# Recurrence gates as 64-row products, products of zeros at the start, a sixth gate product ahead

**Profile.** How to read it: one execution, slowest core, us unless ns; L and a number is a source line. 1 busy time by engine, 2 the same in 40 slices (tenths; PEclk the granted TensorE clock), 3 DMA queues, 4 the chain that set the end, 5 groups by cost and what they waited for, 6 DMA issues and landing times.

```text
span 1935.2 us, 28012 instructions
## 1 busy us (share of the span) xinstructions
PE 1858.1 (96%) x10328; PEld 1466.9 (76%) x10328; DVE 1129.1 (58%) x1649; ACT 653.6 (34%) x1139; POOL 1522.7 (79%) x1047
## 2 busy tenths in 40 slices
PE   7998899999999999998999999999899999989997
PEld 5776568888888877665788888888777777768785
DVE  5677865574366456788546415767746667640242
ACT  5255653110011133666421001123356665730112
POOL 8983249898888898621898878989999998778994
PEclk9999999999999999999999999999999999999999
DMA  5241013343344223300234433532223333223231
GB/s 195 88 153 34 23 41 110 120 141 98 98 131 131 87 77 116 104 23 13 77 102 140 119 96 109 150 117 82 66 83 89 99 90 94 81 66 98 88 98 44
DMA packets 68689, 182.53 MB, mean 94 GB/s; under 512 B 23888, under 2 KB 24144, under 8 KB 68432
## 3 DMA queue, kind: packets, MB, share of 16 engines
q1 hardware_dynamic: 60480, 154.48, 26.2%
q10 hardware_dynamic: 8080, 26.32, 4.3%
HBM read 178.67 MB, written 2.10 MB: 93 GB/s over the span
## 4 chain that ended last, share of the span: by engine, by line
PE 76%; DVE 10%; POOL 7%; issue 4%; ACT 3%; DMA 0%; ACTq 0%; POOLq 0%; DVEq 0%
PE PS L438 23%; PE PS L441 22%; PE PS L442 22%; POOL w_lo L2287 3%; POOL w_hi L2281 3%; DVE work L1847 2%; PE PS L970 1%; DVE PS L1798 1%; PE PS L724 1%; PE PS L564 1%; PE PS L889 1%; PE PS L670 1%; DVE work L1620 1%; PE PS L926 1%; ACT proj L1092 1%
## 5 line engine op out<-in xcount | busy, mean ns | idle before, releaser
L2287 POOL TENSOR_TENSOR w_lo<-raw,w_hi 128x256 fp32r<-128x256 f32 (+2 forms) x608 | 787.6, 1295 | 48.9
L2281 POOL TENSOR_SCALAR w_hi<-raw 128x512 fp32r<-128x512 f32 x240 | 396.8, 1653 | 225.5 <-PE PS L438 215.0
L438 PE MATMUL PS<-a_hi,w_hi 128*128 128x512 f32 x1168 | 465.6, 399 | 18.4 <-POOL w_lo L2287 13.2
L441 PE MATMUL PS<-a_lo,w_hi 128*128 128x512 f32 x1168 | 456.9, 391 | 0.0
L442 PE MATMUL PS<-a_hi,w_lo 128*128 128x512 f32 x1168 | 456.7, 391 | 0.0
L2283 POOL TENSOR_TENSOR w_hi<-raw,const 128x1024 fp32r<-128x1024 f32 (+1 forms) x192 | 338.2, 1762 | 110.9 <-PE PS L438 100.2
L438 PEld LDWEIGHTS PS<-a_hi,w_hi 128*128 128x128 f32 x1168 | 220.1, 188 | 74.5 <-issue 18.0
L442 PEld LDWEIGHTS PS<-a_hi,w_lo 128*128 128x128 f32 x1168 | 220.3, 189 | 46.6
L441 PEld LDWEIGHTS PS<-a_lo,w_hi 128*128 128x128 f32 x1168 | 220.5, 189 | 44.3 <-issue 0.7
L438 PE MATMUL PS<-b_hi,w_hi 128*128 128x512 f32 x552 | 224.3, 406 | 9.0 <-POOL w_lo L2287 5.4
L441 PE MATMUL PS<-b_lo,w_hi 128*128 128x512 f32 x552 | 216.7, 393 | 0.0
(11 more groups left out here) (333 smaller groups left out, 2666.3 us busy)
## 6 DMA issues: line engine op xcount, KB each, us to landing
raw<-weights SPq DMA_DIRECT2D x278, 512.0 KB, 3.5
work<-mod_w ACTq DMA_DIRECT2D x24, 512.0 KB, 3.5
work<-cmp_w ACTq DMA_DIRECT2D x4, 1024.0 KB, 7.2
proj<-cmp_w ACTq DMA_DIRECT2D x4, 1024.0 KB, 5.6
bias<-rpb SPq DMA_DIRECT2D x256, 12.0 KB
rgw<-rgw ACTq DMA_DIRECT2D x8, 256.0 KB, 2.7
out<-xc SPq DMA_DIRECT2D x8, 256.0 KB, 2.6
const<-const SPq DMA_DIRECT2D x1, 1436.5 KB, 15.2
```

The costliest lines, as they stand in the source:

```text
L438: ins = nc.tensor.matmul(out, wh, hi, start=start, stop=False)
L441: nc.tensor.matmul(out, wh, lo, start=False, stop=False)
L2281: G.tensor_scalar(w_hi[:, r, k, :], raw[:, r, k, :], 1.0, None, ALU.mult).then_inc(pool_chain, 1)
L2287: ins = G.tensor_tensor(w_lo[:, r, k, :], raw[:, r, k, :], w_hi[:, r, k, :].bitcast(F32), ALU.subtract)
```

**Old kernel.**

| what | value |
|---|---|
| median of 3 runs | 1937.87 us (1935.64 to 1938.0) |
| the profiled execution | 1936.97 us, its span 1935.2 us |
| PE busy | 1858.1 us (96%) |
| PEld (weight load) busy | 1466.9 us (76%) |
| POOL (GpSimd) busy | 1522.7 us (79%) |
| DVE (VectorE) busy | 1129.1 us (58%) |
| ACT (ScalarE) busy | 653.6 us (34%) |
| mean granted TensorE clock | 0.987 |

**Computes.**

```python
def block_diag(x, w, b):
    xr = x.reshape(B, S, A_BLOCKS, A_BW)                 # A_BW = 64
    return jnp.einsum('bshi,hij->bshj', xr, w).reshape(B, S, C) + b

def rg_lru(x, w_r, b_r, w_i, b_i, lam, reverse):
    r = jax.nn.sigmoid(block_diag(x, w_r, b_r))
    i = jax.nn.sigmoid(block_diag(x, w_i, b_i))
    log_a = -RG_C * r * jax.nn.softplus(-lam)
    a = jnp.exp(log_a)
    u = jnp.sqrt(-jnp.expm1(2.0 * log_a)) * (i * x)
    _, h = lax.associative_scan(_lin_combine, (a, u), axis=1, reverse=reverse)
    return h
...
    y_a = ((h_fwd + h_bwd) * jax.nn.silu(za)) @ w_pa
    y_b = (neighbourhood_attention(q, k, v, rpb) * jax.nn.silu(zb)) @ w_pb
    merged = jax.nn.sigmoid(ga) * y_a + jax.nn.sigmoid(gb) * y_b
    x = x + gate * (merged @ w_o)
```

**Patch.** The recurrence's gate weights, once four 128x128 blocks with zeros off the diagonal, are held as 64-row halves with both gates of a head side by side: a product takes 64 rows of weights and of input, and its result has one gate on the lower 64 partitions and the other on the upper. ScalarE takes each result in two sigmoids of 64 partitions. At the start 34 products of zeros run before the first weights. Six merging-gate products run ahead instead of five, over banks 0, 1, 7 and 4. In the first block the squares of layer 0 come after all scaled copies, the normalisation's ScalarE work moves behind the compressor's copy, the rotation of compressed keys moves from CK1 to CV1, and the half swap of kwn moves from q3 to NK.

```diff
-AHEAD = 5
+AHEAD = 6
+GATE_BANKS = (0, 1, 0, 1, 7, 4)
+GATE_TURN = (0, 1, 7, 4)
+LOW_FROM = 11
-SWAP_AT = {"L5": "kc", "q1": "vc", "q2": "ksl", "q3": "kwn"}
+SWAP_AT = {"L5": "kc", "q1": "vc", "q2": "ksl", "NK": "kwn"}
+WARM = 34
-        rgw = sb("rgw", [P, 4, P])
+        rgw = sb("rgw", [P, 4 * HD])
...
+            pe.wait_ge(zero_ok.sem, zero_ok.seen_by("pe"))
+            for n in range(WARM):
+                nc.tensor.matmul(PS[:, 7, :], proj_r[:, T["gate"], 0:P], proj_r[:, T["gate"], :], start=True, stop=True)
             pe.wait_ge(head_in, 16)
...
                         ins.then_inc(filling((l, "kc2"))[0], 1)
+                    elif name == "CV1":
                         pe.wait_ge(*emptying((l, "kc2")))
                         one((l, "kc2rot"), c_("rot"), kc0[:, :], cols=2 * NC)
...
                     elif p >= 0 and part == "za":
                         near_values(2 * p + 1)
+                        if t == KT:
+                            gemm(("gate", AHEAD - 1), gate_bank(AHEAD - 1), b_hi, b_lo)
...
-                    for m in range(4):
-                        if claim(("rg", t, m), (7, 4, 5, 2)[m]):
-                            pe.wait_ge(*room(("rg", t, m)))
-                        ins = nc.tensor.matmul(PS[:, uses[("rg", t, m)][0], :], rgw[:, m, :], xc[:, t, :],
-                                               start=True, stop=True)
-                        ins.then_inc(filling(("rg", t, m))[0], 1)
+                    for d in range(2):
+                        for h in range(2):
+                            key = ("rg", t, d, h)
+                            if claim(key, (7, 4, 5, 2)[2 * d + h]):
+                                pe.wait_ge(*room(key))
+                        for h in range(2):
+                            key = ("rg", t, d, h)
+                            r = slice(HD * h, HD * h + HD)
+                            ins = nc.tensor.matmul(PS[:, uses[key][0], :], rgw[r, d * P:(d + 1) * P], xc[r, t, :],
+                                                   start=True, stop=True)
+                            ins.then_inc(filling(key)[0], 1)
...
-                    elif name == "Nh":
-                        for t in range(2):
-                            act.wait_ge(*filling((l, "hn", t)))
...
+                    if name == "CK1":
+                        for t in range(2):
+                            act.wait_ge(*filling((l, "hn", t)))
...
-                    for m in range(4):
-                        col = VEC["b_gate"][0] + m * KT + t
-                        act.wait_ge(*filling(("rg", t, m)))
-                        A(rg[:, m, :], PS[:, uses[("rg", t, m)][0], :], ACT.Sigmoid, bias=vec[:, col:col + 1])\
-                            .then_inc(emptied(("rg", t, m)), 1)
-                        act.wait_ge(*emptying(("rg", t, m)))
+                    for d in range(2):
+                        for h in range(2):
+                            key = ("rg", t, d, h)
+                            act.wait_ge(*filling(key))
+                            to = slice(HD * h, HD * h + HD)
+                            for g in range(2):
+                                m = 2 * d + g
+                                col = VEC["b_gate"][0] + m * KT + t
+                                ins = A(rg[to, m, :], PS[HD * g:HD * g + HD, uses[key][0], :], ACT.Sigmoid,
+                                        bias=vec[to, col:col + 1])
+                                if g == 0:
+                                    ins.then_inc(act_chain.sem, 1)
+                                    act.wait_ge(act_chain.sem, act_chain.raised())
+                            ins.then_inc(emptied(key), 1)
+                            act.wait_ge(*emptying(key))
...
+            V.memset(proj[:, T["gate"], :], 0.0).then_inc(dve_chain.sem, 1)
+            dve.wait_ge(dve_chain.sem, dve_chain.raised())
+            CP(proj_r[:, T["gate"], :], proj[:, T["gate"], :]).then_inc(zero_ok.sem, 1)
```

More of the change, by code:

```diff
@@ L262, in rotated, with gate_bank @@
             return keys[:, int(name == "kwn"), 1, :]
+        def gate_bank(n):
+            return GATE_BANKS[n] if n < AHEAD else GATE_TURN[(n - AHEAD) % 4]
         def c_(name):
@@ L371, in build @@
         eps_ok = Signal("eps_ok")
+        zero_ok = Signal("zero_ok")
         blocks_ok = Signal("blocks_ok")
@@ L941, in _ @@
                         gb += 1
[L942 to L947, removed]
+                    else:
+                        gemm(("gate", place_), gate_bank(place_), b_hi, b_lo, within=second)
                     if p >= 0 and part == "q":
@@ L960, in _ @@
                         near_values(2 * p + 1)
+                        if t == KT:
+                            gemm(("gate", AHEAD - 1), gate_bank(AHEAD - 1), b_hi, b_lo)
                 if t < KT:
-                    pe.wait_ge(rgw_in, 16 * (t + 1))
+                    pe.wait_ge(rgw_in, 32 * (t + 1))
                     if t == 0:
                         pe.wait_ge(conv_ok.sem, conv_ok.seen_by("pe", KT))
-                    for m in range(4):
-                        if claim(("rg", t, m), (7, 4, 5, 2)[m]):
-                            pe.wait_ge(*room(("rg", t, m)))
-                        ins = nc.tensor.matmul(PS[:, uses[("rg", t, m)][0], :], rgw[:, m, :], xc[:, t, :],
-                                               start=True, stop=True)
-                        ins.then_inc(filling(("rg", t, m))[0], 1)
+                    for d in range(2):
[9 more added lines that the diff above has]
+                            ins.then_inc(filling(key)[0], 1)
             for n in range(2 * KT):
@@ L977, in _ @@
                 if n + AHEAD < 2 * KT:
-                    gemm(("gate", n + AHEAD), gb % 2, b_hi, b_lo)
-                    gb += 1
+                    gemm(("gate", n + AHEAD), gate_bank(n + AHEAD), b_hi, b_lo)
             for m in range(KT):
@@ L1067, in _ @@
                     act.wait_ge(h_hi.sem, h_hi.raised())
-                    if l == 0:
+                    if l:
+                        square(k)
+                if l == 0:
+                    for k in range(KT):
                         A(work[:, k, :], x[:, k, :], ACT.Square).then_inc(squares.sem, 1)
                         act.wait_ge(squares.sem, squares.raised())
-                    else:
-                        square(k)
                 inverse_rms((l, "ss"), D)
@@ L1237, in _ @@
                             act.wait_ge(*emptying(key))
+                    if name == "CK1":
+                        for t in range(2):
+                            act.wait_ge(*filling((l, "hn", t)))
+                            A(sq[:, t, :], PS[:, uses[(l, "hn", t)][0], :], ACT.Ln, scale=1.0 / GDV, bias=epst[:, 0:1])\
+                                .then_inc(emptied((l, "hn", t)), 1)
+                            act.wait_ge(*emptying((l, "hn", t)))
+                        for t in range(2):
+                            A(sq[:, t, :], sq[:, t, :], ACT.Exp, scale=-0.5).then_inc(rms_ok.sem, 1)
+                            act.wait_ge(rms_ok.sem, rms_ok.raised())
                     if name == "NK":
@@ L1352, in _, with load_gates @@
                         act.wait_ge(h_hi.sem, h_hi.raised())
+            def load_gates(t):
+                for h in range(2):
+                    r = slice(HD * h, HD * h + HD)
+                    act.dma_start(rgw[r, :].rearrange("p (m c) -> p m c", c=HD), a_rgw[t][r, :, r]).then_inc(rgw_in, 16)
             act.wait_ge(gain_ok.sem, gain_ok.seen_by("act"))
@@ L1370, in _ @@
             act.wait_ge(to_dve.sem, to_dve.raised())
-            act.dma_start(rgw[:, :, :], a_rgw[0]).then_inc(rgw_in, 16)
+            load_gates(0)
             for k in range(KT):
@@ L1472, in _ @@
                     act.wait_ge(*emptying(("za", t)))
-                    for m in range(4):
-                        col = VEC["b_gate"][0] + m * KT + t
-                        act.wait_ge(*filling(("rg", t, m)))
-                        A(rg[:, m, :], PS[:, uses[("rg", t, m)][0], :], ACT.Sigmoid, bias=vec[:, col:col + 1])\
-                            .then_inc(emptied(("rg", t, m)), 1)
-                        act.wait_ge(*emptying(("rg", t, m)))
+                    for d in range(2):
+                        for h in range(2):
+                            key = ("rg", t, d, h)
[11 more added lines that the diff above has]
+                            act.wait_ge(*emptying(key))
                     if t + 1 < KT:
-                        act.dma_start(rgw[:, :, :], a_rgw[t + 1]).then_inc(rgw_in, 16)
+                        load_gates(t + 1)
                     for d in range(2):
@@ L1495, in _ @@
                 merging_gate(n)
-                if n == KT + AHEAD - 2:
+                if n == KT + 2:
                     act.wait_ge(*filling(("prod", KT - 1)))
@@ L1526, in _ @@
             TT, TS, STT, CP = V.tensor_tensor, V.tensor_scalar, V.scalar_tensor_tensor, V.tensor_copy
```

(10 more changed lines are left out.)

**Predicted.** TensorE was taken to bound nearly all of the kernel, with ScalarE and VectorE close in the recurrence. +11 - 4.6 - 1.7 - 6 = -1, plus clock losses of 0 to 15 us, likeliest +1: 1939 us, range 1922 to 1955.

**Effect.** Change in run time: +0.78%.

| | median (lowest to highest) | ratio to before, 95% interval |
|---|---|---|
| kernel before | 1937.93 us | |
| changed kernel | 1952.09 us (1950.86 to 1954.14) | 1.0078 [1.0063, 1.0093] |

The account below looks back on a forecast made before the run.

Parts of the forecast that it names:

- The main cause: In the recurrence, sigmoids doubled from four to eight take 5.7 us, not 2.86, freeing the attention scores' bank 2.86 us later.
- Seven tiles cost 1.6 us more each: +11 us: Recurrence turns: 1.1 us overrun at the scores' bank plus 0.5 us for delayed exponentials, over seven tiles.
- The clock: If TensorE's pauses in the recurrence lower the clock, losses of 0 to 15 us come on top of the sum.
- About 1.9 us a tile: Recurrence's gate products of 64 rows run side by side at half of 3.70 us; 15 us of work over eight tiles.
- The compressor's copy: Placed ahead of the normalisation, it was to remove a wait: -4.6 us.
- the rotation: Placed later, it was to remove a wait: -1.7 us.
- The sixth gate product: Fills the 3.6 us before the outputs and spares about 2.5 us of half clock behind it: -6 us.
- The products of zeros: At the start, gain nearly nothing: first weights still come at 11.7 us, and later tiles wait for GpSimd's splitting.

**Why the prediction was right on the cause and wrong on the size.**

- **The main cause, that doubled sigmoids hold the bank of the attention scores: right.** Eight sigmoids took 5.70 us instead of 2.86, TensorE waited 19.6 us for them in all (14.4 + 5.2), and putting the gates back alone took the changed kernel from 1952.09 to 1930.20 us. In the kernel before, taking each gate in two sigmoids of 64 partitions cost 11.8 us by itself (1948.88 against 1937.04). The Trainium skill, in "ScalarE: Activation LUTs", section "What ACT_TABLE_LOAD costs", has an activation cost a fixed part plus a part per element along the free axis. The trace agrees: 0.71 us each (5.70 / 8) with 64 partitions, as with 128 (2.86 / 4).
- **"Seven tiles cost 1.6 us more each: +11 us": the term that was mis-sized.** The seven turns of the loop between the first and the eighth gate products cost 18.0 us: the first nothing, the others 2.3 to 3.5 us each. I took 1.1 us for the bank that the attention scores wait for (1.75 us of slack against 2.86 us more of sigmoids) and 0.5 for the attention's exponentials, which ScalarE takes later and the second half's scores wait for. In one such turn (40.85 us, before 37.72) the bank cost 1.53 us: from the gate products to the scores it was 9.65 us and became 11.18. Counted from the gate products, the exponentials came 4.28 us later: 2.85 for the sigmoids, 0.58 as they began later, and 0.85 as ScalarE issues two weight loads in place of one, which I left out. In the kernel before they ended 1.62 us ahead of the scores that wait for them; past that slack some 2.7 us a turn are left for TensorE to wait, whatever its clock (an estimate from these rows). Where the clock held, in the second turn of the changed kernel, the second half's scores waited 1.17 us for the exponentials. Two sigmoids for each gate in the kernel before, with one load, fit my figure better: a turn of 39.13 us, +1.4. How much the second load costs in the whole kernel was not tested by itself.
- **The clock: named as an addition, and small beside ScalarE's loop.** TensorE came 1.45 us earlier to a bank that came free no earlier, so it stood still for 2.82 us with only small products between. In five of the seven turns the clock then fell to 1.2 GHz, and from the first half's scores to the second half's TensorE took 10.32 us in place of 8.72. Of these 1.60 us only about 0.4 is the clock's own, by an estimate: the exponentials ended 0.47 us ahead of the second half's scores, so at full clock these would have waited for them. With the pause filled by products nobody reads the clock stayed at 2.4 GHz there, but a wait of up to 1.04 us for the exponentials took its place, and the whole came to 1948.34 us, 3.75 us less than the changed kernel.
- **"About 1.9 us a tile" of shorter products: too much.** The saving was 1.45 us: from the start of the gate products to the turned values TensorE took 9.10 us before and 7.65 after, its pause left out. The Trainium skill, in "TensorEngine Tiling (Array Packing)", section "Theoretical Speedup", gives up to a factor of two for one dimension of 64. The trace stays under it: 3.70 us became 1.99 by the modelled durations. And even that was worth nothing for the whole here: with half of each gate left out, so that four 64-row products meet four sigmoids, single turns fell to 36.3 us, but the kernel took 1931.18 us, as with the old products.
- **The compressor's copy (-4.6) and the rotation (-1.7): both failed.** The normalisation's ScalarE work moved behind the copy, and VectorE's part of that normalisation (L1807), which waits for it, came late instead: TensorE's next product waited 5.3 us in two places for it. The rotation's wait of 1.7 became 1.8 for the next VectorE step. I removed two waits from the sum without asking who needs the work that is moved. No run took these two moves back by themselves. With the gates alone put back the recurrence began at 1414.7 us, before the change at 1415.1: no gain.
- **The sixth gate product (-6): right.** With the gates put back, the stretch from the eighth gate products to the end was 7.2 us shorter than before; in the changed kernel 5.6, as its last turn still has the pauses. The granted clock of 1720 to 1760 us rose from 0.91 to 1.00.
- **The products of zeros (nearly nothing): right.** The timeline of TensorE at the start of the changed kernel:

```profile
1.91 10.48 PE L493 MATMUL PS<-proj_r 128*128 128x512 f32 x34 [1.91 <-DVE proj_r L1561]
12.22 0.39 PE L447 MATMUL PS<-a_hi,w_hi 128*128 128x512 f32 x1
...
21.10 0.79 PE L447 MATMUL PS<-a_hi,w_hi 128*128 128x512 f32 x1 [2.71 <-DMA const<-const]
21.69 0.63 PE L450 MATMUL PS<-a_lo,w_hi 128*128 128x512 f32 x1
```

The first tile runs at full clock, then TensorE waits 2.71 us for the constants and starts the second tile at half clock, at 21.10 us where the kernel before started it at 20.56.

The forecast of no change by over 0.2% missed: the kernel is 0.8% slower, though slower had been given the largest chance (0.39). The likeliest time was 1939 us, the sum of the parts -1 us, and the traces differ by +14.6. Some 7 us of the gap are the turns (18.0 against 11). About 8.6 lie ahead of the first gate products, where -6.3 was forecast and +2.3 measured: 6.3 for the two waits of the first block that only changed their name, the rest no more than the spread between traces with the same code there (1414.7 to 1417.4). That the time still lies inside 1922 to 1955 us is partly luck: the upper end left room for losses of clock, and what filled it was mostly ScalarE's loop and the two waits that stayed.

**What to carry to other kernels.**

When an operation is made cheaper on one engine by cutting its result into more pieces for the next, count the next engine's instructions first, its loads too: a sigmoid of ScalarE took 0.71 us here with 64 partitions as with 128, so half the partitions cost the same, and the bank is held twice as long. A faster producer that meets an unchanged release waits longer, and that longer pause may cost the clock too. When a wait is removed by reordering one engine, look up who waits for the work that moved back.

**What the runs showed of the hardware that was not expected.**

- Pauses of 0.76 and 2.06 us with 0.7 us of small products between them were followed by a fall of the clock (granted clock 0.50 in the next 2 us). Pauses alike in length were not always: after 0.21 and 2.06 us in the second turn of the changed kernel, and after 1.19 and 2.06 us behind the last gate products of the kernel with the pause filled, the granted clock was 1.00. So the length of the pauses alone does not tell.
- Eight fp32 products of 64 rows to 64 columns took 3.65 us, as long as four of 128x128 (3.70); four of 64 rows to 128 columns took 1.99.
- Issuing two loads took ScalarE 1.21 us, and 1.28 us passed in all between the last sigmoid and its next instruction; with one load it was 0.33 and 0.41 us (in the kernel before, at 1535.96 us).
